# The output gate of stick-breaking attention done by DVE instead of GpSimd

## The edit

DVE multiplies by the gate directly behind its own sum, and waits for that sum, for the gate's load and for the earlier store of the same buffer. GpSimd no longer has gate multiplications; its loop holds only the value differences of both heads of a turn, each started when the head's values are loaded and the earlier head with the same buffer is done.

```diff
         @block.gpsimd
-            pool.sem_inc(y_done, 2)
...
                 pool.wait_ge(v_loaded[par], at(it, 16 * V, 16 * V))
                 n = at(it, 2 * 4, 4 * par)
+                if not isinstance(it, int):
+                    pool.wait_ge(sum_done, 2 + at(it - 1, GROUPS, (par + 1) * NCH))
...
-            def apply_gate(it, par, g):
-                n = group_index(par, g)
-                if g == 0:
-                    pool.wait_ge(rest_loaded[par], at(it, 16 * REST, 16 * REST))
-                pool.wait_ge(sum_done, 2 + at(it, GROUPS, n + 1))
-
-                pool.wait_ge(y_stored[n % 2], at(it, 16 * GROUPS // 2, 16 * (n // 2 + 1)))
-                pool.tensor_tensor(y_out[n % 2][:], y_sum[n % 2][:], gate[par][:, g * CH:(g + 1) * CH],
-                                   ALU.mult).then_inc(y_done, 1)
-
-            def turn(it, last=False):
-                apply_gate(it, 0, 0)
+            differences(0, 0)
+            differences(0, 1)
+            with pool.Fori(1, TURNS) as it:
+                differences(it, 0)
                 differences(it, 1)
-                for g in range(1, NCH):
-                    apply_gate(it, 0, g)
-                for g in range(NCH):
-                    if g == 2 and not last:
-                        differences(at(it, 1, 1), 0)
-                    apply_gate(it, 1, g)
-
-            differences(0, 0)
-            with pool.Fori(0, TURNS - 1) as it:
-                turn(it)
-            turn(TURNS - 1, last=True)
...
         @block.vector
+            dve.sem_inc(y_done, 2)
...
             def add_halves(it, u):
                 dve.wait_ge(low_copied, 2 + at(it, GROUPS, n + 1))
-                dve.wait_ge(y_done, at(it, GROUPS, n + 1))
                 dve.tensor_tensor(y_sum[n % 2][:], o_ps[g % 2][0:DH, :], o_low[n % 2][:],
                                   ALU.add).then_inc(sum_done, 1)
+                if g == 0:
+                    dve.wait_ge(rest_loaded[par], at(it, 16 * REST, 16 * REST))
+                dve.wait_ge(y_stored[n % 2], at(it, 16 * GROUPS // 2, 16 * (n // 2 + 1)))
+                dve.wait_ge(sum_done, 2 + at(it, GROUPS, n + 1))
+                dve.tensor_tensor(y_out[n % 2][:], y_sum[n % 2][:], gate[par][:, g * CH:(g + 1) * CH],
+                                  ALU.mult).then_inc(y_done, 1)
```

## The program it belongs to

```python
z = q @ k.T * scale                              # per head, causal: key < query
after = exclusive_reverse_cumsum(log_sigmoid(-z))
a = where(causal, exp(log_sigmoid(z) + after), 0)
yb = a @ v
y = concatenate([ya, yb]) * silu(gate)           # the gate of this change
out = y @ w_out + b_out
h = layer_norm(alpha * h + out)
```

## The kernel as it stood

| what | value |
|---|---|
| time, median of 3 | 2041.08 us (2038.07 to 2041.69) |
| span of the profiled execution | 2037.5 us |
| busy over the span: PE, DVE, ACT, POOL | 1769.6, 1250.8, 781.5, 341.2 us |
| busy in 860 to 1403.5 us: PE, DVE, ACT, POOL | 442.01, 533.12, 321.63, 115.53 us |
| POOL gate, `y_out<-y_sum,gate` 64x512, x32 | 62.2 us, median 1766 ns |
| idle time of POOL ahead of them | 412.1 us, 405.7 of it until DVE's `y_sum` |

### One profiled run, no edit

One profiled execution on the slowest core, in us unless ns is written; L12 is line 12 of the kernel. 1 busy time (PEld: TensorE's weight loads), 2 busy tenths in 40 slices (PEclk: granted clock), 3 DMA queues, 4 the chain that ended last, 5 costly groups with the idle time before them and its releaser, 6 DMA issues. The chain is left out here.

```text
span 2037.5 us, 29563 instructions
## 1 busy us (share of the span) xinstructions
PE 1769.6 (87%) x9134; PEld 1473.7 (72%) x9134; DVE 1250.8 (61%) x2303; ACT 781.5 (38%) x1927; POOL 341.2 (17%) x222
## 2 busy tenths in 40 slices
PE   4688999999999999487887788788998999959886
PEld 3566888888887878365666566567998989947775
DVE  8402122121122321699999999995776676768998
ACT  5301111111110010365565565565886776830000
POOL 4100000000000000312212211310222222206554
PEclk8798999999999999789899999997999999969998
DMA  5396233331121431804413440435897978363331
GB/s 169 56 108 167 113 141 117 121 137 62 62 93 55 114 88 41 193 10 91 93 31 67 90 89 14 87 67 131 190 205 184 197 191 192 95 214 138 124 124 72
DMA packets 224187, 230.92 MB, mean 113 GB/s; under 512 B 126996, under 2 KB 187412, under 8 KB 215357
## 3 DMA queue, kind: packets, MB, share of 16 engines
q1 hardware_dynamic: 170540, 162.09, 31.9%
q10 hardware_dynamic: 51424, 62.93, 8.6%
q0 software_dynamic: 2112, 4.73, 3.3%
HBM read 145.03 MB, written 84.67 MB: 113 GB/s over the span
## 5 line engine op out<-in xcount | busy, mean ns | idle before, releaser
L411 PE MATMUL proj<-h_hi,w_hi 128*128 128x512 f32 x1024 | 403.3, 394 | 33.0 <-DVE w_lo L497 29.6
L411 PE MATMUL proj<-h_hi,w_lo 128*128 128x512 f32 x1024 | 400.6, 391 | 0.0
L411 PE MATMUL proj<-h_lo,w_hi 128*128 128x512 f32 x1024 | 400.2, 391 | 0.0
L805 PE MATMUL wt_ps<-ident,W 128*128 128x128 f32 x1088 | 189.3, 292 | 97.3 <-DVE WT_lo L908 95.4
L899 DVE TENSOR_TENSOR_SCAN W<-w,W,zeros 128x512 f32<-128x512 f32 x192 | 266.5, 1388 | 0.0
L805 PEld LDWEIGHTS wt_ps<-ident,W 128*128 128x128 f32 x1088 | 129.8, 146 | 179.7 <-DVE WT_lo L908 105.7
L858 ACT ACTIVATE WT_hi<-wt_ps 128x512 fp32r<-128x512 f32 (+1 forms) x320 | 171.0, 534 | 209.4 <-PE o_ps L825 205.3
L411 PEld LDWEIGHTS proj<-h_hi,w_hi 128*128 128x128 f32 x1024 | 193.5, 189 | 73.9 <-issue 34.6
L521 DVE TENSOR_TENSOR st_lo<-proj,st_hi 128x512 fp32r<-128x512 f32 x64 | 44.0, 691 | 299.7 <-ACT st_hi L469 250.8
L411 PEld LDWEIGHTS proj<-h_hi,w_lo 128*128 128x128 f32 x1024 | 193.2, 189 | 40.7
L411 PEld LDWEIGHTS proj<-h_lo,w_hi 128*128 128x128 f32 x1024 | 193.5, 189 | 39.7
(11 more groups left out here) (116 smaller groups left out, 3138.1 us busy)
## 6 DMA issues: line engine op xcount, KB each, us to landing
w_raw<-in_w_tiles SPq DMA_DIRECT2D x32, 512.0 KB, 3.4
qk_hi_d<-st_hi ACTq DMA_DIRECT2D x16, 1024.0 KB, 3.9
qk_lo_d<-st_lo ACTq DMA_DIRECT2D x16, 1024.0 KB, 6.8
va<-va_d SPq DMA_DIRECT2D x32, 512.0 KB, 10.6
moved<-move_d SPq DMA_DIRECT2D x16, 528.0 KB, 4.2
x_sb<-in_x SPq DMA_DIRECT2D x16, 512.0 KB, 3.7
gate_d<-st_lo ACTq DMA_DIRECT2D x8, 1024.0 KB, 3.9
q_hi<-qk_hi_d SPq DMA_DIRECT2D x16, 512.0 KB, 10.0
```

The source lines that it names most:

```text
L411: last = pe.matmul(acc[s % 4][:], w[j][:, k, :], h[:, k, cols], start=(n == 0), stop=(n == len(passes) - 1))
L805: last = pe.transpose(t_ps[n % 4][:, i * P:(i + 1) * P], W[(turn_index(u) + i) % W_SLOTS][:, j * P:(j + 1) * P], ident[:])
```

## Timing with the edit

Change in run time: +0.33%.

| | before | after |
|---|---|---|
| time, median of 20 runs each | 2037.97 us | 2046.21 us |
| ratio of the times | | 1.0033 (1.0022 to 1.0044) |
| span of the profiled execution | 2037.5 us | 2040.5 us |
| stick-breaking stage, from the start of the first scan to the start of the last `y_sum` | 561.7 us | 569.1 us |

The change made the kernel slower by 0.33%, some 6.7 us (4.5 to 9.0); the two medians lie 8.2 us apart, which is inside that interval. The stage in which it acts grew by 7.4 us. In the two profiled executions the rest of the program took 4.4 us less, which the change does not touch. Each length of the stage is that of one profiled execution.

A forecast was written before the change was run, and what follows sets the result against it. The prediction took DVE to bound the stage where the change acts. It summed 2041 + 23 (gates on DVE) - 13 (GpSimd's hold-ups removed) - 0.5 (earlier last gate) to 2051 us, range 2045 to 2056 us.

The forecast's parts named there:

- DVE bounds the stage, so added DVE work is paid in full: Stage from 860 to 1403.5 us: DVE is busy for 533.12 of 543.5 us, so work added there is paid in full.
- The gate costs DVE 0.72 us each, 23 us in all: Gate products added on DVE: 32 of 64x512, each 0.59 + 0.13 = 0.72 us of DVE's order, 23 us together.
- The product's 0.59 us: DVE's gate product without its wait for the sum: claimed to cost about 0.59 us of DVE's order.
- The wait for the sum just ahead: DVE's gate behind its own sum: a dependent product was claimed to start 0.13 us later than an independent one.
- GpSimd's gates hold up the scans by 0.4 us each, 13 us in all: DVE scans meeting GpSimd's gates: 1.64 us against 1.27 undisturbed; removing 32 gates gives 13 us back.
- The differences cost the same wherever they fall: GpSimd's value differences: as many and as large as before, expected to cost DVE's scans the same wherever they fall.
- The rival: Differences meet fewer scans and take half the loss, about 18 us less, some 2033 us; chance of over 0.2% faster 0.04.
- The waits for earlier stores cost nothing: DVE's gate waiting for the earlier store of its buffer: claimed to cost nothing, as earlier stores had long landed.
- The last gate ends about half a microsecond earlier: Last gate, moved from GpSimd to DVE: claimed to end about half a microsecond earlier, counted as 0.5 us less.

## Review

### Why the prediction had the sign and the mechanism, and missed two sizes

The kernel became slower by 0.33% (0.22 to 0.44), about 6.7 us, because DVE bounds the stick-breaking stage and the gate costs it more there than GpSimd's gate did. Running the kernels with the gate left out altogether gives both prices. On DVE the 31 gates that lie inside the stage cost it 569.1 - 543.5 = 25.6 us. On GpSimd they had cost the same stage 561.7 - 544.7 = 17.0 us, nearly all of it by holding up DVE's scans: their busy time falls from 397.2 to 380.4 us with the gate left out. The value differences, which GpSimd computes between its gates, give back another 1.2 us by their new places. 25.6 - 17.0 - 1.2 = 7.4 us, which is the growth of the stage from 561.7 to 569.1 us. With the differences left at their old places DVE's gates cost 571.7 - 544.7 = 27.0 us and the new places gave back 2.6, so the split between these two terms depends on the order in which they are taken.

**DVE bounds the stage, so added DVE work is paid in full: right.** Taking the gates off DVE shortened the stage by 25.6 us and the whole kernel to 0.79% below before. TensorE's granted clock moved as well, 0.95 before, 0.91 after and 0.98 without gates, a mean over stretches at either level (1.2 and 2.4 GHz), but PE was busy for 457 to 470 of 562 to 569 us and waited for DVE's subtraction for 94 us before and 87 after (from 860 to 1390 us). With DVE's gate moved behind its next scan and subtraction, the stage was 0.7 us shorter than before although the clock was lower, 0.93. So a lower clock does not by itself lengthen the stage; I read it as following the pace, which was not tried by itself.

**The gate costs DVE 0.72 us each, 23 us in all: a little too small, 25.6.** The product's 0.59 us was nearly right, 0.61. The wait for the sum just ahead was set at 0.13 us, from two dependent 128x256 products that read SBUF; behind this sum, which reads PSUM, the rows show 0.18 us (0.78 from start to start instead of 0.60), and 0.35 more in three places. The first gate met GpSimd's differences and lost 1.2 us. Together this is 26.7 us by the rows; DVE's other work in the stage took 1.1 us less than without the gates. With the gate moved behind the next scan and subtraction in DVE's order, the wait vanished and the stage fell by 8.0 us to 561.0, of which 6.6 are the waits. The Trainium skill, in VectorE: DVE Perf Modes, section The DRAIN you can't avoid, says of a chain of copies with a semaphore after each that "the semaphore costs nothing extra here". In this kernel DVE also waits on the semaphore of the operation just ahead, and that does cost, 0.18 us; here the measurement decides.

**GpSimd's gates hold up the scans by 0.4 us each, 13 us in all: the step that failed, 17.0 us.** The mechanism held. With the gate left out of the kernel before, the stage was 17.0 us shorter. With a gate product added on GpSimd behind DVE's own, the stage grew by 10.8 us, and by 32.7 when it started on the sum, in most places 0.03 us ahead of DVE's. What failed was to take one row, a scan of 1.64 us against 1.27, as the price of all. In the kernel before, 27 gates stood away from the differences, and the operations that met them lost 13.0 us by the rows, 0.48 each: 0.37 where the gate fell between two 128x512 scans, 0.37 to 0.70 where it met the short scans at a head's start, and 0.8 in three places, such as this one, where GpSimd's product was longer:

```profile
1203.75 1.26 DVE L899 TENSOR_TENSOR_SCAN W<-w,W,zeros 128x512 f32<-128x512 f32 x1
...
1203.98 2.52 POOL L755 TENSOR_TENSOR y_out<-y_sum,gate 64x512 f32<-64x512 f32 x1 [4.24 <-DVE y_sum L916]
...
1204.94 0.65 DVE L908 TENSOR_TENSOR WT_lo<-wt_ps,WT_hi 128x512 fp32r<-128x512 f32 x1
1205.53 2.05 DVE L899 TENSOR_TENSOR_SCAN W<-w,W,zeros 128x512 f32<-128x512 f32 x1
```

Four further gates ran directly ahead of a block of differences: the seven blocks together cost DVE 35.3 us before and 31.3 with the gate left out, the other 4.0 of the 17.0. Of these, 3.6 fall on the four blocks with a gate ahead. Why GpSimd's product was longer in those three places was not tried. One more record does not fit the picture, and is not explained: this gate is shown as 7.51 us long, four scans beside it kept their 1.26 us, and only a short scan at its end lost 0.44 us.

```profile
1313.37 7.51 POOL L755 TENSOR_TENSOR y_out<-y_sum,gate 64x512 f32<-64x512 f32 x1 [18.35 <-DVE y_sum L916]
```

The Trainium skill, in SBUF — State Buffer, section Who interferes with whom, has the rule: a DVE instruction with two SBUF inputs contends with a GpSimd instruction that reads SBUF, and the one that is issued first goes through. The traces agree, but for that one record: beside a GpSimd gate product, scans and gates with two SBUF inputs lose 0.37 to 1.11 us, and the subtraction from PSUM stays at 0.65. Where the product started 0.05 us behind DVE's gate, the gate kept its 0.68 us and the next scan lost 1.0.

**The differences cost the same wherever they fall: nearly right.** With DVE's gates and the differences put back to their old places, the stage took 571.7 us instead of 569.1; without any gate the same move was worth 1.2 us. The rival, that half of what they cost might go and the kernel end near 2033 us, did not happen. Each of the seven blocks costs DVE 4.1 to 4.3 us after the change (the first one 3.3), against 4.3 to 5.9 before, where some had a gate beside them. In all, DVE lost 30.9 us beside the differences, against 33.2 in the kernel before with only its gates left out.

**The waits for earlier stores cost nothing: right.** Of the 4.3 us that DVE sat idle ahead of 31 gates, 1.4 ended with the sum, in three places, and the rest is 0.1 us for each of the others; no store shows as releaser.

**The last gate ends about half a microsecond earlier: right.** From the start of the last sum to the end of its gate it was 2.0 us on GpSimd and 1.5 us on DVE.

The forecast of +10 us was thus too high by some 3 us, from +23 for +25.6 and -13 for -18.2 (the gates' 17.0 and the differences' 1.2). With the measured terms the sum is 25.6 - 18.2 - 0.5 = 6.9 us, next to the measured 6.7. It was also set on a median of three runs, 2041.08 us, that lay 3 us above the later median of twenty, 2037.97. The measured median, 2046.21 us, is near the lower end of 2045 to 2056; before's median times the ratio is 2044.7, just under it. The range was too narrow below for a base that uncertain.

### What to carry to other kernels

Work on GpSimd that reads SBUF is not free for a saturated DVE: what it costs is the part of it that is still running when DVE's next operation with two SBUF inputs comes, or somewhat less, and this is to be added up over the rows, not taken from one. Moving a small product from GpSimd to DVE pays only if DVE's own time for it is less than that loss; here, over the 31 gates of the stage, 0.83 us stood against 0.55 each. When an operation must stay on DVE, put something independent between it and its source: this alone took 8.0 us off the stage, though the ratio of the whole time to before fell only from 1.0033 to 1.0017.

### What the runs showed of the hardware that was not expected

- A start some 0.75 us later cut the price of the same GpSimd product to a third. Just ahead of DVE's gate it cost DVE 1.11 us, and the stage 32.7 us in all. Started behind the gate, 0.15 us into a scan, it cost the next scan 0.37 us and the stage 10.8 us, with GpSimd's product stretched from 1.27 to 2.18 us instead.
- Close together, the order of two starts decides who is held up, not how much is lost. Started 0.03 us ahead of DVE's gate, GpSimd's product took 1.27 us and held up the gate by 1.11 us; started 0.05 us behind it, in three places of the same run, it took 1.78 us, and the scan behind the gate lost 1.0 us.
- A DVE product that waits for the DVE sum just ahead of it starts 0.78 us after the sum's start where an independent operation starts after 0.60.
